# Hybrid decoder step on eight cores: another order of the first steps on even cores, and prefix gate logits in bf16 parts on odd cores

**Profiler page.** How to read it: one execution, slowest core, us unless ns; L and a number is a source line. 1 busy time by engine, 2 the same in 40 slices (tenths; PEclk the granted TensorE clock), 3 DMA queues, 4 the chain that set the end, 5 groups by cost and what they waited for, 6 DMA issues and landing times.

```text
span 2590.6 us, 37733 instructions; the slowest of 8 cores (2513.7 to 2590.6 us)
## 1 busy us (share of the span) xinstructions
PE 2455.1 (95%) x13921; PEld 1288.1 (50%) x14012; DVE 1052.9 (41%) x2054; ACT 676.6 (26%) x1324; POOL 149.7 (6%) x285
## 2 busy tenths in 40 slices
PE   1698999999999999999999999999999999999997
PEld 1354545454455555555554555545545554554553
DVE  2631535355454233221223544434443443345357
ACT  2333444444111222100012532112201220221134
POOL 0000000000000000000000000000000000000000
PEclk9998999999999999999999999999999999999999
DMA  8142455454566576643253243333235323433344
GB/s 207 33 92 72 90 139 98 131 107 100 134 156 167 146 173 168 190 66 66 49 143 66 43 73 66 70 66 66 42 62 98 66 40 67 81 66 64 66 84 155
DMA packets 85461, 250.38 MB, mean 97 GB/s; under 512 B 8180, under 2 KB 10340, under 8 KB 82694
## 3 DMA queue, kind: packets, MB, share of 16 engines
q0 software_dynamic: 40464, 144.79, 32.0%
q1 hardware_dynamic: 44808, 103.08, 11.9%
HBM read 345.72 MB, written 46.52 MB: 151 GB/s over the span
## 4 chain that ended last, share of the span: by engine, by line
PE 91%; DMA 2%; DVE 2%; issue 2%; ACT 2%; SPq 0%; another core or an unknown queue 0%; DVEq 0%; POOL 0%; ACTq 0%; POOLq 0%
PE ps L916 86%; DMA ring<-wflat 1%; DMA a_S<-sgla 1%; PE ps L1103 1%; PE ps L1096 1%; PE ps L1072 1%; PE ps L1083 1%; ACT L1220 1%; PE ps L929 0%; DMA a_xb<-xo 0%; PE ps L942 0%; PE ps L1080 0%; DVE a_nT L1489 0%; DVE a_alr L1489 0%; ACT a_Ao L1220 0%
## 5 line engine op out<-in xcount | busy, mean ns | idle before, releaser
L916 PE MATMUL ps<-a_nT,ring 128*128 128x406 bf16 (+3 forms) x4224 | 757.5, 338 | 5.1 <-ACT a_ogT L1220 4.3
L916 PE MATMUL ps<-a_n2T,ring 128*128 128x406 bf16 (+1 forms) x4224 | 727.6, 334 | 0.0
L916 PEld LDWEIGHTS ps<-a_nT,ring 128*128 128x128 bf16 x4224 | 408.2, 98 | 335.4 <-issue 28.2
L916 PEld LDWEIGHTS ps<-a_n2T,ring 128*128 128x128 bf16 x4224 | 408.5, 97 | 318.1 <-issue 1.6
L916 PE MATMUL ps<-ring,a_actb 128*128 128x512 bf16 (+1 forms) x1693 | 355.2, 380 | 2.5 <-issue 1.0
L2100 POOL DMA_DIRECT2D ring<-wflat x280 | 148.8, 542 | 2353.2 <-PE ps L916 2334.2
L916 PEld LDWEIGHTS ps<-ring,a_actb 128*128 128x128 bf16 (+1 forms) x1728 | 159.2, 99 | 198.1 <-issue 13.0
L1489 DVE TENSOR_TENSOR a_z<-a_z,ps 128x512 f32<-128x512 f32 x216 | 147.4, 687 | 250.8 <-PE ps L916 249.2
L1492 DVE TENSOR_SCALAR a_gc<-a_gte,sb_cst 128x404 f32<-128x404 f32 (+3 forms) x176 | 66.9, 380 | 367.8 <-ACT a_gte L1220 367.8
L1495 DVE SCALAR_TENSOR_TENSOR a_gc<-a_gte,sb_cst,a_gc 128x404 f32<-128x404 f32 (+3 forms) x352 | 188.5, 535 | 38.1 <-DVE a_gc L1495 1.4
L1220 ACT ACTIVATE a_asb<-ps 128x406 bf16<-128x406 f32 (+1 forms) x132 | 66.8, 506 | 516.6 <-PE ps L916 516.6
(11 more groups left out here) (127 smaller groups left out, 1397.7 us busy)
## 6 DMA issues: line engine op xcount, KB each, us to landing
ring<-wflat POOLq DMA_DIRECT2D x272, 512.0 KB, 7.4
a_S<-sgla SPq DMA_DIRECT2D x64, 512.0 KB, 5.3
o_glas<-a_S SPq DMA_DIRECT2D x64, 512.0 KB, 3.4
a_xb<-xo SPq DMA_DIRECT2D x9, 1024.0 KB, 16.3
a_z<-xo SPq DMA_DIRECT2D x9, 1024.0 KB, 9.7
y<-a_z SPq DMA_DIRECT2D x18, 512.0 KB, 2.7
o_glap<-a_U SPq DMA_DIRECT2D x4, 512.0 KB, 2.8
ring<-wflat POOLq DMA_DIRECT2D x8, 256.0 KB, 8.5
```

The costliest lines, as they stand in the source:

```text
L916: ins = pe.matmul(ps[p0:p0 + M, b, 0:N], lhsT=lhs(kc), rhs=rhs(kc), start=kc < split, stop=kc >= kcn - split)
```

**Starting point.**

| | before |
|---|---|
| time, median of 3 runs | 2591.08 us (2590.34 to 2594.97) |
| time of the profiled execution | 2592.14 us |
| span of its slowest core (core 4) | 2590.6 us |
| TensorE matmul busy in that span | 2455.1 us (95%) |
| VectorE busy / ScalarE busy | 1052.9 us (41%) / 676.6 us (26%) |
| share of TensorE in the chain that ended last | 91% |
| DMA, mean over the span | 97 GB/s |

**Reference program.**

```python
def layer(x, conv_prev, gla_prev, ffn_prev, chunk, ...):
    n = rmsnorm(x, norm_mix_g)
    proj = n @ w_in                                   # (B, L, IN_COLS)
    cb, cc, ch, q, k, v, g, a_lr, gate_a, gate_b = jnp.split(proj, SPLIT_POINTS, axis=-1)
    uc, conv_new = causal_dwconv(cc * ch, conv_prev, conv_mix_w)
    y_a = (cb * uc) @ w_conv_out
    logit = (a_lr @ w_gate_up + b_gate).astype(jnp.float32)   # a_lr has 16 columns
    logg = jax.nn.log_sigmoid(logit) / GATE_TAU
    o, S = gla_chunked(q, k, v, logg, gla_prev, chunk)        # S_t = diag(alpha_t) S_{t-1} + k_t^T v_t
    y_b = (rmsnorm(o, gla_norm_g) * jax.nn.silu(g)) @ w_gla_out
    merged = jax.nn.sigmoid(gate_a) * y_a + jax.nn.sigmoid(gate_b) * y_b
    h = x + merged @ w_o
    ...                                               # ConvFFN on h
```

**Change tried.** On even cores the weight plan has V and both G blocks of head 0 first, then K and Q. POOL no longer holds the first V block until the third token tile has landed; the second and third blocks wait for tiles 4 and 7. The V products begin at the transposes of tile 5, with tile 1, so that a product reads a tile that was transposed four tiles before. All four column blocks of G come in one piece ahead of K and Q, and the prep steps of head 0 move from there into the G products of head 1, one after each product (catch_up). The sample steps in the conv mixer are a little denser on even cores (0.38 in place of 0.30 for each product).

On odd cores the prefix logits use the same six-part bf16 product as lg: w_split moves from M to the start, alr_pre is split and spread like alr_own, and logit_pre waits for the spreads. The alr_pre of the second and third part comes one unit earlier. A quarter more of the M evictions goes to ScalarE. The layout is adapted to it.

```diff
@@ -117,9 +117,9 @@
     else:
         pl.append(("w_in", 0, 16, O_V, 512))
         pl.append(("w_in", 0, 16, O_G, 256))
+        pl.append(("w_in", 0, 16, O_G + 256, 256))
         pl.append(("w_in", 0, 16, O_K, 256))
         pl.append(("w_in", 0, 16, O_Q, 256))
-        pl.append(("w_in", 0, 16, O_G + 256, 256))
     for h in range(4) if prefix else range(1, 4):
         pl.append(("w_in", 0, 16, O_G + 512 * h, 256))
         pl.append(("w_in", 0, 16, O_G + 512 * h + 256, 256))
...
@@ -307,6 +308,7 @@
             if i + 1 < nt[0]:
                 self.add("pre1", i + 1)
             self.do(("pre2", i, 1))
+        self.add("w_split")
         self.add("alr_pre", 0, banks=(self.dbank(),))
         logit(0)
         logit(1)
@@ -319,15 +321,14 @@
                                        [("pre2", z, 0)], [("pre2", z, 1)]]):
                 aux[8 * (p - 1) + k] = items
         for u, (hf, h, dk) in enumerate(self.units):
-            turn = u % 8 == 7 and u + 1 < U
-            if turn:
+            if u % 8 == 6 and u + 2 < U:
                 self.add("alr_pre", hf + 1, banks=(self.dbank(),))
             if u + 2 < U and u % 8 < 6:
                 logit(u + 2)
-            if turn:
+            self.add("KP", u, banks=(self.dbank(),), blk=h)
+            if u % 8 == 7 and u + 1 < U:
                 logit(u + 1)
                 logit(u + 2)
-            self.add("KP", u, banks=(self.dbank(),), blk=h)
             if u + 1 < U:
                 self.add("decay", u + 1)
             if u > 0:
@@ -350,7 +351,6 @@
             a, n = R.NT_ALL[i]
             k = max(t for t, (t0, _) in enumerate(R.TILES) if t0 < a + n) + 1
             ms.insert(2 * k, [("alr_own", i)])
-        ms[9].append(("w_split",))
         ms += [[it] for it in self.gates(0)]
         for _ in range(2):
             for it in ms.pop(0):
@@ -372,18 +372,17 @@
         nt = len(R.TILES)
         third = [max(t for t, (t0, _) in enumerate(R.TILES) if t0 < a + n) for a, n in R.NT_ALL]
         bv = self.next_blk()
+        order = list(range(1, 1 + R.NFULL)) + [R.NCH]
+        small = list(range(1 + R.NFULL, R.NCH)) + [0]
 
         def v(ti):
             self.add("V", 0, ti, banks=(self.dbank(),), blk=bv)
-
-        def g(c, i, b):
-            self.add("G", 0, c, i, banks=(self.dbank(),), blk=b)
         self.add("own1", 0)
         self.add("own1", 1)
         for i in range(nt):
             self.do(("own2", i, 0))
-            if i >= 2 and R.TILES[i - 1][1] == 128:
-                v(i - 1)
+            if i >= 5:
+                v(order.pop(0))
             self.do(("own2", i, 1))
             if i + 2 < nt:
                 self.add("own1", i + 2)
@@ -396,45 +395,42 @@
                 if third[x] + 2 == i:
                     self.do(("lg", 0, 0, x))
                     self.do(("lg", 0, 1, x))
-        v(R.NCH)
-        for t in range(1 + R.NFULL, R.NCH):
-            v(t)
+        for ti in order:
+            v(ti)
         self.do(("lg", 0, 0, 2))
         self.do(("lg", 0, 1, 2))
-        self.add("g1", 0, 0)
-        v(0)
-        self.add("g1", 0, 1)
-        self.add("g2", 0, 0)
-        self.add("g2", 0, 1)
-        self.add("p3")
-        b = self.next_blk()
-        for c in range(2):
-            for i in range(3):
-                g(c, i, b)
+        for ti in small:
+            v(ti)
+        for item in [("g1", 0, 0), ("g1", 0, 1), ("g2", 0, 0), ("g2", 0, 1), ("p3",)]:
+            self.do(item)
+        for g2 in range(2):
+            b = self.next_blk()
+            for j in range(2):
+                for i in range(3):
+                    self.add("G", 0, 2 * g2 + j, i, banks=(self.dbank(),), blk=b)
         b = self.next_blk()
         for dk in range(2):
             for i in range(3):
                 self.add("K", 0, dk, i, banks=(self.dbank(),), blk=b)
         gates = self.gates(1)
+        lg = [it for it in gates if it[0] == "lg"]
         b = self.next_blk()
         for i in range(3):
             for dk in range(2):
                 self.add("Q", 0, i, dk, banks=(self.dbank(),), blk=b)
-                self.do(gates.pop(0))
-        todo = self.prep(0)
-        b = self.next_blk()
-        for c in range(2, 4):
-            for i in range(3):
-                g(c, i, b)
-                for _ in range(2):
-                    if gates:
-                        self.do(gates.pop(0))
-                    elif todo:
-                        self.do(todo.pop(0))
-        for it in todo:
-            self.do(it)
-        self.smp_ready = 1
-        self.add("smp_first")
+                self.do(lg.pop(0))
+        for it in gates:
+            if it[0] != "lg":
+                self.do(it)
+        self.pend = self.prep(0)
+
+    def catch_up(self):
+
+        if self.pend:
+            self.do(self.pend.pop(0))
+            if not self.pend:
+                self.smp_ready = 1
+                self.add("smp_first")
 
     def prep(self, h):
         todo = [("smp_kd", h)]
@@ -452,6 +448,7 @@
                 for j in range(2):
                     for i in range(3):
                         self.add("G", h, 2 * g2 + j, i, banks=(self.dbank(),), blk=b)
+                        self.catch_up()
                         self.smp_tick(SR_G)
             ci = 0
             b = self.next_blk()
@@ -507,25 +504,26 @@
                 ticks[0] += 1
             else:
                 self.smp_tick(rate)
+        rate_c = SR_C if R.NPRE else SR_C + 0.08
         for c2 in range(4):
             b = self.next_blk()
             for j in range(2):
                 for i in range(3):
                     self.add("CC", 2 * c2 + j, i, banks=(self.dbank(),), blk=b)
-                    tick(SR_C)
+                    tick(rate_c)
             if c2 == 0:
                 self.add("stl", banks=(self.bank(BT),))
             b = self.next_blk()
             for j in range(2):
                 for i in range(3):
                     self.add("CH", 2 * c2 + j, i, banks=(self.dbank(),), blk=b)
-                    tick(SR_C)
+                    tick(rate_c)
                 self.add("conv", 2 * c2 + j)
             b = self.next_blk()
             for j in range(2):
                 for i in range(3):
                     self.add("CB", 2 * c2 + j, i, banks=(self.dbank(),), blk=b)
-                    tick(SR_C)
+                    tick(rate_c)
         for c in range(8):
             self.add("uo", c, banks=(self.dbank(),))
         self.add("uo_out")
...
@@ -848,6 +848,7 @@
         self.ln_pre, self.scan_pre, self.decay = sem("prefix_ln"), sem("prefix_scan"), sem("prefix_decay")
         self.hi, self.lo, self.whi, self.wlo = sem("alr_hi"), sem("alr_lo"), sem("wg_hi"), sem("wg_lo")
         self.a6 = [sem("a6_%d_spread" % i) for i in range(3)]
+        self.a6p = [sem("a6_prefix%d_spread" % i) for i in range(3)]
         self.w6 = sem("w6_spread")
         self.ln, self.scan, self.eb, self.dl = sem("gate_ln"), sem("gate_scan"), sem("gate_decays"), sem("dl_made")
         self.kds, self.sbf = sem("kds_made"), sem("sbf_made")
@@ -958,11 +959,11 @@
         elif kind == "logit_pre":
             hf, h, dk = P.units[a[0]]
             c = 2 * h + dk
-            q.wait_ge(S.wg, 16)
-            q.wait_ge(*drained("alr_pre", hf))
+            q.wait_ge(S.w6, 80)
+            q.wait_ge(S.a6p[hf], 80)
             clear(bk[0])
             w, c0 = R.PW[hf], R.PCOL[hf]
-            pe.matmul(ps[:, bk[0][0], 0:w], lhsT=L.wg[0:16, c * 128:(c + 1) * 128], rhs=L.alrp[0:16, c0:c0 + w],
+            pe.matmul(ps[:, bk[0][0], 0:w], lhsT=L.W6[0:96, c * 128:(c + 1) * 128], rhs=L.A6[0:96, c0:c0 + w],
                       start=True, stop=True).then_inc(S.full[bk[0][0]], 1)
         elif kind == "KP":
             hf, h, dk = P.units[a[0]]
@@ -1205,6 +1206,11 @@
     return n // 16, i, p_, dk, 2 * g, r, [8 * g + r, 8 * g + 4 + r]
 
 
+def on_act(dc, kh):
+
+    return kh == 0 or dc % 4 == 1
+
+
 def act_program(act, P, L, S, C, K):
 
     R = P.R
@@ -1245,6 +1251,11 @@
         if kind == "pre1":
             i, = a
             rms1(i, L.xb[K.xbuf[i]][0:R.PT[i][1], :], L.xnp[0:R.PT[i][1], i, :], R.PT[i][1])
+        elif kind == "alr_pre":
+            hf, = a
+            c0, w = R.PCOL[hf], R.PW[hf]
+            q.wait_ge(*drained("alr_pre", hf))
+            go(L.A6[0:16, c0:c0 + w], L.alrp[0:16, c0:c0 + w], AF.Copy).then_inc(S.hi, 1)
         elif kind == "logit_pre":
             u, = a
             hf, h, dk = P.units[u]
@@ -1293,10 +1304,10 @@
             go(L.W6[0:16, :], L.wg[0:16, :], AF.Copy).then_inc(S.whi, 1)
         elif kind == "M":
             dc, kh = a[0] // 2, a[0] % 2
-            if kh == 0:
+            if on_act(dc, kh):
                 b = filled(bk[0])
                 for x in range(2):
-                    ins = go(L.Mt[x][:, dc, :], ps[:, b, x * 256:(x + 1) * 256], AF.Copy,
+                    ins = go(L.Mt[2 * kh + x][:, dc, :], ps[:, b, x * 256:(x + 1) * 256], AF.Copy,
```

(26 more changed lines are left out.)

**Forecast.** After their first 220 us the even cores, which set the end, were taken as bound by TensorE; early on, order, not transfer, limits it. 2591 - 35 (G's earlier start) - 9 (moved prep) = 2547 us, 2534 to 2564 in 8 of 10 cases.

**Effect.** Change in run time: -0.91%.

The changed kernel takes 2569.09 us (median of 3 runs, 2567.10 to 2569.81), against 2591.08 us before: ratio 0.9909, 95% interval 0.9887 to 0.9932, a gain of about 24 us by the ratio and 22 us by the medians. The forecast gain was 44 us.

What follows compares the result with a forecast made beforehand.

Steps and rivals of the forecast that it cites:

- The even cores set the end: Whole kernel: core 4 spans 2590.6 us, core 7 2521.0, so only shortening even cores counts until odd ones stand 70 us nearer.
- the room that they had: Odd cores: the 70 us by which they may come nearer to the even cores before they count for the end.
- The moved preparation: Prep moved into the next head's G on even cores: removes the 7.25 us wait and a little around it, counted as 9.
- G's start: Start of head 0's G products on even cores: at 96 us in place of 130.79, which saves 35 us.
- the start of the V products: Even cores' start: V weights stream from about 11 us beside the first tiles, so V products can begin near 45 us.
- one rate, 252 GB/s: Early transfers: tiles, V and both G blocks, some 14.3 MB as written on chip, land by about 65 us at 252 GB/s.
- the stretch from there to G: First V product to G: V products, transposes and gate products make about 47 us, plus a few of VectorE waits.
- The rival: Even cores: early V weights starve token tiles, G begins no earlier, prep stalls head 1's products: 2598 us; slower given 0.03.
- The odd cores were expected to wait 15 to 25 us: Odd cores' start: spreads may delay first prefix products 15 to 25 us; cheaper logits give back about as much.

Runs made afterwards that it cites:

- new start alone: Changed kernel, even cores keeping only V weights first and V products from tile 5's transposes; G order, prep, sample rate as before the change: 2582.39 us, ratio 0.9968.

**Why the prediction was wrong in size and right in direction.**

The forecast was 2547 us; measured were 2569.09, against 2591.08 before. Main cause of the measured outcome: on even cores the new order transposes three more tiles ahead of the first V product, which used to stand in front of them, so that fewer are left between the V products, and it has the attention's preparation (prep) done between head 1's G products. From the first V product to G it takes 56.3 to 64.7 us in place of 75.1 to 76.7, and from G to head 1's K 119.9 us in place of 129.7 in the mean. G's gain is 11.4 us and not 16, since the first V product comes 5.0 us later in the mean (59.4, before 54.5). The new start alone took 8 us off (ratio 0.9968, 0.9956 to 0.9979), the whole change 24 (0.9909, 0.9887 to 0.9932), and by the even cores' mean spans (2586.6, 2575.0 with the new start alone, 2564.7) the two parts are worth 11.6 and 10.3 us (9 and 14 by the means over all executions). That V's weights are fetched earlier has no share in it: held back again, the kernel took 2567.00 us. The shortfall against the forecast is made in G's start, 23 us later than forecast, in two parts. The first V product came 14 us later than forecast, since transfers held it to about 55 us and VectorE's splitting of the gate weights cost some 5 more on three cores. The rest is low-rank gate inputs and gate logits between the token tiles, priced at a few us of waits: with them taken out, the stretch from the first V product to G fell to 45.7 to 46.8 us on three cores.

1. **The even cores set the end: right.** With the even part of the change alone the kernel took 2568.78 us, the same as with both. The odd cores' own part made them 6 to 14 us longer, inside the room that they had.

2. **The moved preparation was put at 9 us: right.** Together with G made in one piece, which no run separates from it, it is worth about 10 us: 9.8 from G's start to head 1's K, 10.3 by the spans of the profiled executions, 14 by the means over all. The longest wait in it, 7.25 us before, is 4.49 after.

3. **G's start was put at 96 us, 35 us earlier: this step failed.** It came at 120.35 us on the profiled core (130.79 before), 119.0 in the mean of the even cores, 11.4 us earlier. Two terms of the sum were mis-sized, by 14 and by 8 to 9 us in the mean.

   The first was the start of the V products, put at 45 us. It came at 55.6 to 61.3 us on the four even cores, where it had been 52.1 to 56.7 before. The forecast priced the transfers at one rate, 252 GB/s of bytes written on chip: tiles 0 to 5 (5.4 MB) and V (2.1 MB) take 30 us by it, and from about 11 us on they are there at 41. The rate itself did no harm. The float32 weights, which are written as bf16, do cost more for each byte written than the tiles. Transfers of the first 70 us of the kernel before on core 4 (queue, packets, MB, share of the time of 16 engines):

```profile
q1 hardware_dynamic: 2311, 9.60, 44.1%
q0 software_dynamic: 1296, 4.26, 34.2%
```

   That is 0.342 x 70 / 4.26 = 5.6 us for each MB of weights (q0) and 0.441 x 70 / 9.60 = 3.2 us for each MB of tiles (q1). But tiles 0 to 5 and V then take about 17 + 12 = 29 us, as much as by the one rate. Three things were left out instead. The first is what else the engines carry: constants, the next tiles and the beginning of G's block. By 47 us they had moved 9.0 MB on core 4 and not 7.5, and from 10 to 56 us 11.4 (same columns, core 4 of the changed kernel):

```profile
q1 hardware_dynamic: 1972, 8.19, 54.8%
q0 software_dynamic: 983, 3.17, 42.5%
```

   So tile 5 was there at 46.9 us on that core. The second is the work behind it, for which the forecast had some 4 us: about 9 went into its normalising, the eviction of tile 4 and the gate inputs that stand ahead of the first V product in TensorE's order. The third is VectorE: on the other three even cores tile 5 was normalised only at 51.2 to 52.2 us, its last wait being for transposes behind the splitting of the gate weights. With the split moved behind tile 8 (and the logits late) the first V product came at 54.5 to 56.0 us on all four. The V stream does slow the tiles on core 4, from 3.3 to 4.2 us between the starts of their normalising (V held back, tiles 1 to 4) to 6.4 to 9.0, as far as tile 5.
   The Trainium skill's page "DMA: Bandwidth & Descriptors", section "SWDGE vs HWDGE vs iDMA", says that each DMA engine takes turns between its software-fed and its hardware-fed queues; the trace of core 4 agrees, with those 3.3 to 4.2 us between tiles alone and 6.4 to 9.0 beside the weights. On the other three cores the wait stands mostly ahead of tiles 1 and 2 (7.7 to 12.5 us at its longest), and the turns are not to be seen in it.

   The second was the stretch from there to G, put at 47 us of TensorE's work and a few us of waits. It took 56.3 to 64.7 us. The 47 themselves were right: with the gate inputs and logits taken out from between the tiles the stretch took 45.7 to 46.8 us at full clock on three cores, and 51.8 on the fourth, whose granted clock was 0.81 from 70 to 110 us. The few us of waits were not. The sums and splits of the gate inputs stand on VectorE between the evictions of the tiles, so that TensorE waited 10.4 us for nT, the transposed tiles, on core 4; and the first logits stand in TensorE's order until their spread has landed, 6.33 us there (0.4 to 3.6 on the other three), after which a V product takes 5.06 us in place of 3.62. In the window from 60 to 80 us the granted clock was 0.83:

```profile
60.00:80.00 20.00, 10.88 (x65) 5.70 (x64) 10.29 (x11) 7.28 (x13) 0.58 (x2) 0.83 0.57 124
```

   Taking away only the logits' wait moved G by 3.9 us in the mean; taking the gate inputs away as well moved it by 13 to 20 on the three cores, to 99.4, 105.5 and 100.7 us. That kernel took 2559.59 us in one run, and its even cores 2554.2 us in the mean of ten spans, against 2563.8 of twelve for the changed kernel: about 10 us less.

4. **The rival, early V weights that starve the tiles so that G begins no earlier: half true.** The tiles are slowed as it said, and on three even cores the first V product comes 3 to 6 us later than with V held back. But G comes only 1 us later in the mean (119.0 against 118.0), 11 earlier than before the change, and the time is the same: tile 5 and V both have to land before the first V product in this order, whichever goes first. That prep would stall head 1's G products did not happen; the longest wait there is 4.49 us.

5. **The odd cores were expected to wait 15 to 25 us at the start and to gain as much from cheaper logits.** Core 7 waited 25.4 us for the first spread, whose 12 KB transfers landed 11 to 14 us after their issue (medians) in the crowd of tiles and weights, and the cheaper logits gave back less than that: its span grew by 10.5 us. It cost nothing in the time.

**What to carry to other kernels.**

Before counting on an earlier load, add up everything that the DMA engines carry until then (here 9.0 MB by 47 us and not 7.5), what else must land before the first product that uses it, and the work that follows the landing (here 9 us). When products are pulled apart from the tiles that feed them, look at what other work stands between the tiles on the evicting engine: here the gate inputs and logits set the pace, and once they were moved the stretch fell from between 58 and 65 us to between 45.7 and 46.8 on three cores. An order that hides a short chain (transposes, scores, masks) between products of the next stage is worth its waits, and those can be read from the trace before.

**What the runs showed of the hardware.**

- Weights converted from float32 to bf16 by the transfer took 5.6 us of all 16 engines for each MB written, the plain tile loads 3.2 (first 70 us of the kernel before, core 4).
- Transfers of 12 KB that landed 1.7 to 2.6 us after issue beside little other traffic (medians, kernel before, even core) took 11.2 to 13.5 us on an odd core in its first 60 us, while tiles and weights were landing.
- Cores with the same program differ at the start: the first V product of the changed kernel came at 55.6 us on one even core and at 61.3 on another, and the later one started G earlier (117.6 against 120.4 us).
